# Moving four groups of modulation blocks to other places of the state-space stage, in the first layer

**Profiler page.** The page is one execution under the profiler, slowest core; times in us unless marked ns, Lnnn a source line. Parts: engine busy times, 40 slices in busy tenths (PEclk is TensorE's granted clock), DMA queues, the critical chain, the costliest instruction groups (busy, mean ns, idle before and its releaser), DMA issues.

```text
span 1410.4 us, 21236 instructions
## 1 busy us (share of the span) xinstructions
PE 1392.7 (99%) x8369; PEld 1288.7 (91%) x8369; DVE 928.5 (66%) x1531; ACT 669.5 (47%) x1249; POOL 125.8 (9%) x102
## 2 busy tenths in 40 slices
PE   6999999999999999999999999999999999999998
PEld 3989888888999999999989998898889999999998
DVE  6677666775566675767666877688737675656463
ACT  4647555343635424252536565454344453435251
POOL 0001203330001000000010111052100100000000
PEclk9999999999999999999999999999999999999999
DMA  9665427765346677745335442356343334334431
GB/s 363 198 219 171 139 76 249 214 223 166 105 145 216 209 245 275 227 150 159 124 95 177 115 118 75 90 172 201 120 135 118 122 119 126 129 120 129 126 120 45
DMA packets 191193, 222.99 MB, mean 158 GB/s; under 512 B 11262, under 2 KB 156790, under 8 KB 191094
## 3 DMA queue, kind: packets, MB, share of 16 engines
q1 hardware_dynamic: 191094, 221.64, 49.2%
HBM read 217.58 MB, written 4.03 MB: 157 GB/s over the span
## 4 chain that ended last, share of the span: by engine, by line
PE 93%; DVE 3%; ACT 1%; DMA 1%; issue 0%; SPq 0%; ACTq 0%; DVEq 0%
PE bank L798 25%; PE bank L799 24%; PE bank L800 24%; PE bank L818 2%; PE bank L819 2%; PE bank L820 2%; PE bank L842 1%; PE seg_ps L1006 1%; PE y_ps L1027 1%; DVE tb L1858 1%; PE y_ps L1017 1%; DMA dts<-in_w_mod_dram 1%; PE seg_ps L842 1%; PE y_ps L1126 1%; PE seg_ps L1126 1%
## 5 line engine op out<-in xcount | busy, mean ns | idle before, releaser
L1700 DVE TENSOR_TENSOR wlo<-raw,whi 128x1024 fp32r<-128x1024 f32 (+1 forms) x288 | 355.0, 1240 | 201.7 <-ACT whi L1262 199.9
L798 PE MATMUL bank<-ahi,whi 128*128 128x384 f32 (+1 forms) x1280 | 444.4, 347 | 0.0
L1262 ACT CAST whi<-raw 128x1024 fp32r<-128x1024 f32 (+1 forms) x288 | 295.9, 1035 | 300.6 <-PE bank L800 207.9
L799 PE MATMUL bank<-alo,whi 128*128 128x384 f32 (+1 forms) x1280 | 432.9, 338 | 0.0
L800 PE MATMUL bank<-ahi,wlo 128*128 128x384 f32 (+1 forms) x1280 | 432.8, 338 | 0.0
L798 PE MATMUL bank<-bhi,whi 128*128 128x384 f32 x768 | 264.2, 344 | 0.3 <-DVE tb L1996 0.3
L799 PE MATMUL bank<-blo,whi 128*128 128x384 f32 x768 | 259.4, 338 | 0.0
L800 PE MATMUL bank<-bhi,wlo 128*128 128x384 f32 x768 | 259.3, 338 | 0.0
L798 PEld LDWEIGHTS bank<-ahi,whi 128*128 128x128 f32 x1280 | 241.2, 188 | 17.9 <-issue 16.0
L799 PEld LDWEIGHTS bank<-alo,whi 128*128 128x128 f32 x1280 | 241.4, 189 | 3.5 <-issue 2.9
L800 PEld LDWEIGHTS bank<-ahi,wlo 128*128 128x128 f32 x1280 | 241.1, 188 | 0.0
(11 more groups left out here) (295 smaller groups left out, 1430.9 us busy)
## 6 DMA issues: line engine op xcount, KB each, us to landing
raw<-in_w_mlp_dram SPq DMA_DIRECT2D x128, 512.0 KB, 3.6
raw<-in_w_in_dram SPq DMA_DIRECT2D x104, 512.0 KB, 3.9
raw<-in_w_mod_dram SPq DMA_DIRECT2D x64, 512.0 KB, 6.2
raw<-in_w_ssd_o_dram SPq DMA_DIRECT2D x16, 512.0 KB, 3.3
raw<-in_w_out_dram SPq DMA_DIRECT2D x16, 512.0 KB, 3.4
arena_g<-in_w_mod_dram SPq DMA_DIRECT2D x13, 512.0 KB, 4.9
arena_s<-in_w_mod_dram SPq DMA_DIRECT2D x12, 512.0 KB, 6.3
ahead_rows<-acs_rows SPq DMA_DIRECT2D x12, 512.0 KB, 5.1
```

What stands on the lines that cost most here:

```text
L798: nc.tensor.matmul(dst, uh[:, k, tm_cols(m)], hi[k0 + k], start=first and k == 0, stop=False)
L799: nc.tensor.matmul(dst, uh[:, k, tm_cols(m)], lo[k0 + k], start=False, stop=False)
L1262: nc.scalar.copy(dst, src).then_inc(hi_ready, 1)
L1700: nc.vector.tensor_tensor(rest, full, top.bitcast(F32), ALU.subtract).then_inc(lo_ready, 1)
```

**Timings so far.**

| what | before |
|---|---|
| time, median of 3 runs | 1412.58 us (1412.02 to 1412.61) |
| the profiled execution | 1412.16 us, span 1410.4 us |
| TensorE busy, share of span | 1392.7 us, 99% |
| VectorE busy | 928.5 us, 66% |
| ScalarE busy | 669.5 us, 47% |
| DMA issues from one queue, SyncE's | 222.99 MB in all, mean 158 GB/s |
| DMA, window 229 to 236 us | 335 GB/s |
| TensorE waits of 180 to 345 us | one, 0.3 us |
| granted TensorE clock | 1.0 throughout |

**Reference program.**

```python
def layer(x, cvec, p, ctx):
    sh1, sc1, g1, sh2, sc2, g2 = jnp.split(jax.nn.silu(cvec) @ p['w_mod'] + p['b_mod'], 6, axis=-1)
    h = rmsnorm(x, p['norm1_g']) * (1.0 + sc1) + sh1
    x = x + g1 * token_mixers(h, p, ctx)       # pool, attention, state-space scan, gates, output projection
    h = rmsnorm(x, p['norm2_g']) * (1.0 + sc2) + sh2
    return x + g2 * (jnp.square(jax.nn.relu(h @ p['w_mlp1'])) @ p['w_mlp2'])

def ssd_chunked(x, dt, A, B, C, init_state):   # per direction, chunks of 128 tokens
    cb = C_c @ B_c.T                           # the inner products
    w_intra = cb * exp(where(causal, acum_i - acum_j, -inf))
    y_diag = w_intra @ (x * dt)                # inside a chunk
    ...                                        # chunk states, and y_off from the state that enters
```

**Change tried.** Of the four groups in this stage, the first stands behind fill 15 instead of fill 13, right before the products inside the first chunk (`ydiag(0, 0)`); the second stays behind fill 17; the third goes from fill 22 to fill 24, before `ydiag(1, 0)`; the fourth from fill 27 to fill 26, behind `ydiag(1, 1)`. The dictionary drives the unit order and so the order of the loads as well.

```diff
-              ("fill", 13): range(16, 20), ("fill", 17): range(20, 24), ("fill", 22): range(24, 28),
-              ("fill", 27): range(28, 32)}
+              ("fill", 15): range(16, 20), ("fill", 17): range(20, 24), ("fill", 24): range(24, 28),
+              ("fill", 26): range(28, 32)}
...
                     else:
                         fill(slot[0], lambda: pv(11))
                         inner_products()
-                    first_mod2("fill", (13, 22)[g])
                     pe.wait_ge(state_loaded, (l * 2 + g + 1) * 32)
                     transposes4(1, stage[:, 1])
                     fill(slot[1])
                     transposes4(2, stage[:, 2])
                     fill(slot[2])
+                    first_mod2("fill", (15, 24)[g])
                     ydiag(g, 0)
                     state_sum(3, 2)
                     fill(slot[3])
...
                     ydiag(g, 1)
-                    if g == 0:
-                        first_mod2("fill", 17)
+                    first_mod2("fill", (17, 26)[g])
                     end_state(6, 1)
                     fill(slot[5])
                     fill(slot[8])
-                    if g:
-                        first_mod2("fill", 27)
```

**Outcome.** The edit cost 0.73% of the run time.

| | before | after |
|---|---|---|
| time, median | 1412.59 us | 1423.28 us |
| lowest to highest (6 executions each) | 1412.02 to 1413.12 | 1421.01 to 1423.39 |
| ratio, 95% interval | | 1.0073 (1.0063 to 1.0084) |
| the profiled execution | 1412.16 us | 1421.01 us |

The change makes the kernel 10.7 us slower. Of the six executions after, four took 1423.3 to 1423.4 us and two 1421.0 and 1421.6 us; the trace is of the fastest.

The account below looks back on a forecast made before the run. TensorE, busy 99% of the span, was taken to bound the kernel; a stall of 6 to 6.5 us, its own work changing at most 0.3 us and nothing given back, led to 1418.6 us, range 1415.8 to 1421.2 us.

Parts of the forecast that it names:

- a load waiting in SyncE's queue: SyncE's queue: the second row-load pair, waiting for the pick, holds fill 18 back from 234.86 to about 246.0 us.
- an issue at 246.0 us: SyncE's queue: fill 18 goes out at about 246.0 us, at some 0.4 us an issue.
- 5.9 us to landing: Fill 18's load: takes 5.9 us in a burst, there at about 251.7 us instead of before 242.14 us.
- The rest of the chain: ScalarE and VectorE after landing: cast 1.0, low part 1.2 to 2.1, weighing 1.2 to 2.1, bank read 0.5 us.
- the lower end, 6.0 us: TensorE before fill 17's bank is emptied: the low end of the predicted 6 to 6.5 us stall.
- a stall of 6 to 6.5 us on the bounding engine: TensorE, first layer's state-space stage: resumes at about 255.6 us instead of 249.07 us, a stall of 6 to 6.5 us.
- no later wait gives the loss back: After the stall: nothing later waits on TensorE's idle time, so none of the 6 to 6.5 us is given back.
- the forecast loss (6.0): Whole kernel: slower by the stall on TensorE, 1418.6 us predicted; chance of slower by over 0.2% was 0.86.
- TensorE's own work: TensorE: moved groups stand in fp32 matmul runs before and after, so at most 0.3 us either way.
- The third and fourth groups: Later groups' loads: they bring bursts too, but fill 27 should land before its exponential is due; nothing counted.
- the queue's order: SyncE's queue: the row-load pair moves to unit 21, ahead of units 22, 23 and fill 18; stall 6 to 6.5 us.

**Why the prediction was right about the cause and wrong about the size.**

**The cause, as predicted and as measured.** The prediction said that a load waiting in SyncE's queue would hold back a weight load behind it, and it did. Moving the first group of modulation units from behind the stage's first fill (a gemm unit between the scan's small matmuls; number 13) to behind its third (15) renumbers the units, and a pair of row loads that hangs on a number comes ahead of two modulation units and fill 18 in SyncE's one queue. Its second load waits until VectorE has picked from the buffer it overwrites, so fill 18 was issued at 246.17 us instead of 234.86 us and was there at 252.57 us. ScalarE and VectorE split fill 18 before they weigh the second chunk and empty the PSUM bank that TensorE needs next, and TensorE, which bounds the kernel, stood 7.84 us instead of 0.27 us. That is the main cause of the 10.7 us. With the pair alone put back behind fill 19 the wait shrank to 2.94 us and the loss from 10.7 to 3.6 us. With the row loads alone put early in the otherwise old order, the kernel lost 6.8 us, with a wait of 5.41 us at the same instruction.

**The wait was sized 1.1 to 1.6 us too short.** The prediction added an issue at 246.0 us and 5.9 us to landing, taken from a burst of the kernel before, and wrote 251.7 us; the sum is 251.9. The load went out at 246.17 us and needed 6.4 us behind a row load and two modulation units. The rest of the chain was 3.9 us in the sum and 3.96 in the trace. TensorE resumed at 256.53 us instead of 255.6: 7.57 us more waiting instead of 6 to 6.5. The forecast then used the lower end, 6.0 us.

**The step that failed: it counted only the wait.** "That is a stall of 6 to 6.5 us on the bounding engine" was made the whole loss, and what the stall does to the matmuls behind it was put at nothing without a reason. But the granted clock fell to 0.50 (1.2 GHz of 2.4) while TensorE stood, and the twelve matmuls behind the wait took 4.01 us instead of 2.22, another 1.8 us. With eight matmuls of zeros in the wait the same twelve took 2.21 us at a granted clock of 1.00. That is the price at this place; of the whole kernel's time the zeros saved 0.9 us in the traced executions, while two later waits took 0.8 us back. The Trainium skill, "TensorE: Matmul & The Clock Gate", section "What's actually happening", has TensorE's clock at half rate when the engine has been idle; by that rule the trace agrees, with 0.50 granted from 254 to 260 us.

**The account in the trace.** 7.57 us of wait, 1.79 us of slow matmuls, 0.12 us in the small matmuls behind them, 0.11 us gained before: 9.37 us at the first matmul of fill 18 (265.50 against 256.13 us). The span grew by 8.8 us; 0.3 us came back in a later wait of 1.1 instead of 1.4 us, and some 0.3 us is left unassigned. The prediction that no later wait gives the loss back held, but for that 0.3 us.

**What stays open.** The traced execution is the fastest of six, 1421.01 us, and four took about 2.3 us more. Which wait or clock stretch holds those 2.3 us can't be said from this trace. The clock alone does not explain the slowest: 2.3 us lost at half clock would lower the mean granted clock of the execution by about 0.0016 (an estimate from 4.6 us at 0.50 in 1420 us), and both the fastest and the slowest are on record with 0.996. The median's 10.7 us is thus explained as far as about 8.8. Of the 4.7 us between the forecast loss (6.0) and the measured one, the traced execution holds 2.8, from the longer wait and the lower clock less what came back; 1.9 stay open.

**What was put at nothing.** TensorE's own work was said to change by at most 0.3 us; up to the wait it gained 0.11 us. The third and fourth groups were counted as nothing, and moved alone they gave 1411.98 against 1412.29 us, with no wait of TensorE in the stage.

**What the prediction had not named.** Fill 18's buffer in the ring of eight is freed by the moved units about 4 us later than it was by fill 14, and its load then runs in a crowd. With the row loads put back, 2.94 us of waiting and 3.6 us of time were left. That the late buffer and the crowd make this rest is read from the trace (DMA engines busy 99% from 240 to 248 us, 8.2 us from issue to use); no run took either away. The prediction put all on the queue's order; putting the pair back splits the wait of 7.84 us into 4.9 us for the order and 2.9 us for the rest, of which 0.27 us was there before the change.

**Why a late load costs so much.** With the late load kept and only the splits of fills 18 and 19 moved one fill later, TensorE waited 0.25 us for fill 18, and the kernel took 1416.65 us, 4.7 us above before. What it lost there was mostly a wait of 3.14 us for fill 19 and the lower clock behind it. So fill 18's load was late not for TensorE, but for two engines that split it ahead of more urgent work. The Trainium skill, "DMA: Bandwidth & Descriptors", section "Anatomy of one DMA — SWDGE (gpsimd) path", says that any semaphore wait happens on the issuing sequencer before dispatch. The trace agrees for SyncE's queue: no issue between 238.5 and 243.8 us, and a DMA share of 0.06 from 242.4 to 244.0 us with four weight transfers standing behind the wait.

**What to carry to other kernels.**

Where loads hang on positions in a unit order, moving units moves the loads too: write the queue's order out before and after, and look for a load with a wait of its own that has come ahead of one that was due early. Then follow the late buffer to the first engine that touches it in program order, not to the one that multiplies with it. And to a wait of several us on TensorE add the matmuls that will run at the lower clock behind it, here 1.8 us on 7.8 at the place; keeping the clock up saved 0.9 us of the whole kernel's time.

**What the runs showed of the hardware.**

- In the state-space stage the clock fell in waits of 7.84 us (the changed kernel), 5.41 us (the row loads early in the old order) and 3.14 us (the splits one fill later), and not in one of 2.94 us (the row loads put back). At half clock a 128x384 fp32r matmul follows the last at 0.32 us instead of 0.18.
- The length of one wait does not settle it. At 22 to 25 us of the changed kernel's trace the granted clock is 0.50 as well, and no wait of TensorE between 8 and 22 us was longer than 1.0 us. A like fall, between 21 and 26 us, is in three other traces (the row loads put back, and both with zeros) and not in that of the kernel before. Before the first matmul TensorE waited 7.3 to 7.5 us in both kernels, with 1.00 on record.
- A plain fp32 matmul of 512 columns with a stationary tile only 31 wide took 0.87 us (sixteen in a row 13.92 us, all to the same output rows). The matmuls of the modulation units, 512 columns each and 32 wide, write to different groups of 32 output rows, and the eight of a group of four units took 1.86 us, 0.23 us each. That the different rows make the difference is not shown by a run.
- In these timelines part of the price of a plain fp32 matmul of 512 columns stands in the next instruction: the fp32r matmul behind it is listed with 0.74 us where its like takes 0.34. Starts alone gave 0.46 us for a matmul that took 0.87 us in a row of sixteen.
